# A hybrid encoder layer on eight cores: attention's values as the stationary side, weight buffers in token blocks, head gates by sigmoid

## The chip, the cores and the metric

One Trainium2 chip, eight of its cores. Each core computes the output rows of its own 128 of the 1024 tokens and recomputes for itself what it needs of the others; the cores exchange nothing. The metric is the time on the device of the slowest core, in microseconds.

## What is computed

One encoder layer in float32, with SEQ = D_MODEL = 1024. Three mixers share an input projection: neighbourhood attention (8 heads of 64), gated linear attention (GLA) and HGRN2, both in two directions.

```python
h = rmsnorm(x, norm1_w) * (1 + scale1) + shift1
p = h @ w_in                    # q, k, v of attention; GLA; HGRN2; three gates
s = einsum('bhrqd,bhrjkd->bhrqjk', qg, k_band) + bias   # masked by a -1e30 bias
o_na = softmax(s) @ v_band
o_gla = rmsnorm(gla(...), gla_norm_w) * silu(gla_g)     # head gates
o_hg  = rmsnorm(gla(...), hgrn_norm_w) * silu(hg_g)
merged = sum(sigmoid(gate_b) * (o_b @ w_proj_b) for b in (na, gla, hg))
x = x + gate1 * (merged @ w_out)
h = rmsnorm(x, norm2_w) * (1 + scale2) + shift2
x = x + gate2 * ((silu(h @ w_ffn_gate) * (h @ w_ffn_up)) @ w_ffn_down)
return rmsnorm(x, final_norm_w)
```

## The kernel before

**Split products.** Most weight products are made from two halves: a weight W (float32) is copied by ScalarE to a rounded high half HI (`high_part`, L998, 128 x 2048) and VectorE writes the rest as low half LO over the loaded buffer RAW (`low_part`, L549 to L554). TensorE adds three products, high x high, low x high, high x low (`split_product`, L599). Some weights (output projection, first up piece) are used unsplit.

**The weight stream.** The weights come in 79 pieces w0 to w78 of at most 1 MiB (`PIECES`, L56), with 24 pieces of the modulation (ada) between (`STREAM`, L104). Around the change: w10 is the last GLA value piece (`P_GV1`), w11 to w13 queries, w14 and w15 attention keys, w16 and w17 values (`LAST_HS` is w17), w18 and w19 queries, w20 to w23 head gates g, w24 to w35 branch gates, w36 to w41 the branch projections, w42 to w45 the output projection, w46 to w67 feed-forward up and w68 to w78 down. SyncE issues all loads in the stream's order (L467 to L542). A planner (L125 to L154) gives each its buffer: a ring of four (`RING`), and pairs that are free only for a part of the time (`JOINS`, L115): "spread" (two strided buffers in the token area after w17), "keys", "na", "bias", "gates". Ahead of a load SyncE waits until the buffer's last user is done, or, for a first use, for the event of its pair (L484 to L500). So w43 and w44 ("bias") wait for the unit of w35, the last gate. `SPLIT_AT` and `LOW_AT` say at which piece's turn the high and the low half of a later piece are made, `high_ahead` and `low_ahead` (L201 to L215) hold them back in critical stretches.

**The order of work.** Each engine runs one hand-written list over the pieces p in order. TensorE does the units of p and what is hung behind it; ScalarE makes high halves and empties the banks (`evacuate`); VectorE makes low halves and the elementwise work.

**Attention** (`attend`, L816 on TensorE, L1179 on ScalarE, L1605 on VectorE) is spread over ten steps k, behind the units of w20 to w29. Step k makes the scores of head k (128 own queries x 640 keys, L826), VectorE adds the bias and takes the maximum (L1613), ScalarE the exponential and its sum (L1184). A step later TensorE turns the five 128 x 128 tiles of weights (L769) and ScalarE copies them to NPT (L1166). Another step later TensorE multiplies them by the values:

```python
last = pe.matmul(PV[:, h * 64:(h + 1) * 64], NPT[h % 2][:, n * P:(n + 1) * P],
                 NV[:, n, h * 64:(h + 1) * 64], start=(n == 0), stop=(n == 4))
```

so NPT is the stationary side, and queries lie on the output's partitions. In the last step VectorE scales each head by the reciprocal of its sum (L1623). The result is turned like the other two branches' (`ot1`, four turns at piece `OT1_AT` = w34; `ot0`, eight turns at w32), evicted as high half OTH by ScalarE (L1203) and as low half OTL by VectorE (L1628), for the projections.

**Gates.** The head gates g stay raw in GG; behind step 9 ScalarE makes Silu of them (L1269) and Sigmoid of the first six branch gates (L1271), each with a table load; VectorE multiplies (`head_gates`, L1598). The eight attention biases of 320 KB come in pairs ahead of w21 to w24 (L515 to L519). Gate rows go to DRAM ahead of w26 and come back, spread over the partitions (G1, G2), ahead of w29 (L520 to L530).

**Projections** (w36 to w41) run on TensorE while VectorE multiplies each by its gate and adds (`merge`, L1635) and makes low halves. The output projection's pieces are multiplied in two halves (`out_half`); `residual` (L1647) then gives X1, whose turn (L759) leads to the second norm and the feed-forward stage.

## Time and profile before

| what | value |
|---|---|
| time, median of 3 runs (lowest to highest) | 566.25 us (566.25 to 566.46) |
| the profiled execution's own time | 568.86 us |
| its span, slowest core (core 1) | 567.1 us |
| spans of the eight cores | 560.8 to 567.1 us |
| PE busy | 539.7 us (95%) |
| DVE busy | 404.3 us (71%) |
| ACT busy | 329.8 us (58%) |
| read from HBM | 116.23 MB |
| DMA, share of the time of 16 engines | 61.9% |

PE is TensorE, PEld its weight loads, DVE VectorE, ACT ScalarE, POOL GpSimd, SP SyncE. All times count from the start of the span of core 1, unless another core is named. L606 is the line of `split_product`; a float32 product without halves shows as two records.

### The profile page before, as it was taken

How to read it: one execution, taken by the hardware profiler on the slowest of the kernel's cores; microseconds unless marked ns; L12 is line 12 of the kernel's file. 1: busy time of each engine (PE TensorE's matmuls, PEld its weight loads, DVE VectorE, ACT ScalarE, POOL GpSimd, SP SyncE). 2: the span in 40 equal slices, each digit the busy share in tenths (PEclk: the TensorE clock that was granted, in tenths of full speed). 3: DMA queues.
4: the chain of work that ended last, by engine and by line, in shares of the span. 5: the costliest groups of instructions: out<-in, count | busy, mean ns of one | idle time of the engine just before them, and what ended most of it. 6: DMA issues, size and time to landing. Idle time of an engine off the chain costs nothing.

```text
span 567.1 us, 9589 instructions; the slowest of 8 cores (560.8 to 567.1 us)
## 1 busy us (share of the span) xinstructions
PE 539.7 (95%) x3816; PEld 480.3 (85%) x3816; DVE 404.3 (71%) x632; ACT 329.8 (58%) x434; POOL 30.0 (5%) x32
## 2 busy tenths in 40 slices
PE   6699999999999999999999999999999979999995
PEld 4278898888858987989999998888987859999995
DVE  3587966999784663794856665655789458999894
ACT  5576734333225823846745246866995358888861
POOL 0000000000000000002545200000000000000000
PEclk9999999999999999999999999999999989999998
DMA  8997777251232405317202249999799999999920
GB/s 225 333 324 219 244 232 273 90 158 37 75 150 84 176 32 192 149 55 233 86 9 75 75 121 298 334 310 336 258 307 285 336 326 331 343 343 336 343 107 37
DMA packets 21795, 117.37 MB, mean 207 GB/s; under 512 B 2152, under 2 KB 6648, under 8 KB 8952
## 3 DMA queue, kind: packets, MB, share of 16 engines
q1 hardware_dynamic: 21752, 116.77, 61.9%
q8 instruction: 30, 0.49, 0.4%
q14 instruction: 13, 0.11, 0.1%
HBM read 116.23 MB, written 0.53 MB: 206 GB/s over the span
## 4 chain that ended last, share of the span: by engine, by line
PE 61%; DVE 14%; ACT 12%; DMA 8%; issue 3%; SPq 1%; ACTq 0%; DVEq 0%
PE BANK L606 42%; DMA RAW<-in_stream 8%; PE PG L625 4%; ACT HI L998 3%; DVE LO L553 2%; PE PM L769 2%; PE PG L782 2%; PE PG L826 2%; DVE RAW L1350 2%; DVE XB L1554 2%; PE PG L799 1%; PE BANK L680 1%; ACT XT L1034 1%; ACT HS L1031 1%; DVE HS L1399 1%
## 5 line engine op out<-in xcount | busy, mean ns | idle before, releaser
L553 DVE TENSOR_TENSOR LO<-RAW,HI 128x2048 fp32r<-128x2048 f32 x72 | 162.1, 2259 | 30.0 <-ACT HI L998 28.5
L606 PE MATMUL BANK<-HI,HS 128*128 128x256 f32 x880 | 162.3, 286 | 2.2 <-DVE LO L553 1.8
L998 ACT ACTIVATE HI<-RAW 128x2048 fp32r<-128x2048 f32 x72 | 136.0, 1892 | 28.0 <-DMA RAW<-in_stream 18.3
L606 PEld LDWEIGHTS BANK<-HI,HS 128*128 128x128 f32 x880 | 137.0, 192 | 4.7 <-DVE LO L553 2.2
L606 PE MATMUL BANK<-LO,HS 128*128 128x256 f32 x440 | 124.4, 283 | 0.0
L606 PE MATMUL BANK<-HS,HI 128*128 128x512 f32 (+1 forms) x384 | 110.5, 366 | 0.0
L606 PEld LDWEIGHTS BANK<-LO,HS 128*128 128x128 f32 x440 | 84.3, 192 | 0.0
L606 PEld LDWEIGHTS BANK<-HS,HI 128*128 128x128 f32 x384 | 69.7, 188 | 10.3 <-issue 0.2
L606 PE MATMUL BANK<-HS,LO 128*128 128x512 f32 (+1 forms) x192 | 69.6, 362 | 0.0
L1350 DVE CUSTOM_DVE_ANT_0 RAW<-RAW,CB 128x1024 f32<-128x1024 f32 x34 | 41.6, 1224 | 17.2 <-DMA RAW<-in_stream 16.2
L606 PE MATMUL BANK<-HI,H2H 128*128 128x256 f32 x168 | 48.7, 290 | 0.4 <-DVE H2L L1670 0.4
L606 PE MATMUL BANK<-LO,H2H 128*128 128x256 f32 x168 | 47.1, 280 | 0.0
L606 PE MATMUL BANK<-HI,H2L 128*128 128x256 f32 x168 | 47.0, 280 | 0.0
L573 POOL TENSOR_TENSOR XB<-PXO 128x384 f32<-128x384 f32 x28 | 29.8, 1093 | 285.3 <-DVE QD L1572 261.6
L606 PEld LDWEIGHTS BANK<-HS,LO 128*128 128x128 f32 x192 | 36.1, 188 | 4.7
L606 PEld LDWEIGHTS BANK<-HI,H2H 128*128 128x128 f32 x168 | 31.8, 189 | 0.8 <-issue 0.8
L606 PEld LDWEIGHTS BANK<-HI,H2L 128*128 128x128 f32 x168 | 31.8, 189 | 0.0
L606 PEld LDWEIGHTS BANK<-LO,H2H 128*128 128x128 f32 x168 | 31.6, 188 | 0.0
L1086 ACT ACTIVATE FB<-BANK 128x512 f32<-128x512 f32 x8 | 4.8, 599 | 29.3 <-PE BANK L606 15.3
L1466 DVE TENSOR_TENSOR_SCAN PX<-FB,CK 128x128 f32<-128x128 f32 x42 | 17.9, 425 | 5.2 <-ACT FB L1158 3.8
L1554 DVE TENSOR_TENSOR XB<-XB,K 128x384 f32<-128x384 f32 x14 | 12.1, 866 | 7.7 <-ACT XB L1177 7.5
L1067 ACT ACTIVATE V<-BANK 128x256 f32<-128x256 f32 x16 | 6.2, 385 | 19.4 <-PE BANK L606 16.6
(295 smaller groups left out, 821.1 us busy)
## 6 DMA issues: line engine op xcount, KB each, us to landing
RAW<-in_stream SPq DMA_DIRECT2D x100, 1024.0 KB, 10.7
XT<-in_xt SPq DMA_DIRECT2D x4, 1024.0 KB, 12.2
BIAS<-in_bias SPq DMA_DIRECT2D x8, 320.0 KB, 9.8
RAW<-in_stream SPq DMA_DIRECT2D x2, 512.0 KB, 6.4
G<-gate_rows SPq DMA_DIRECT2D x2, 512.0 KB, 12.0
CSTG<-in_cst SPq DMA_DIRECT2D x1, 640.0 KB, 7.4
XO<-in_xo SPq DMA_DIRECT2D x1, 512.0 KB, 11.7
NF<-in_nfin SPq DMA_DIRECT2D x1, 512.0 KB, 12.7
```

Of the source, the lines that this page charges most:

```text
L553: ins = engine.tensor_tensor(part(LO, k, *c), part(RAW, k, *c), high_cols(p, *c).bitcast(F32), ALU.subtract)
L573: tell(engine.tensor_tensor(level_half(l, d, half), v[:, :, :, c], r[:, :, :, c], ALU.subtract), diff_ready[d])
L606: last = pe.matmul(to, l, r, start=(begins and k == 0 and m == 0), stop=(ends and k == n - 1 and m == 2))
L625: last = pe.matmul(to, l[:, t, :], r, start=(t == 0 and m == 0), stop=(t == KF - 1 and m == 2))
L769: last = pe.transpose(PM[:, n * P:(n + 1) * P], src, IDENT)
L782: last = pe.matmul(PG[rows, d * P:(d + 1) * P], KDT[:, n, rows], (VA if d == 0 else V)[:, n, cols], start=(m == 0), stop=(m == len(ns) - 1))
L826: last = pe.matmul(PG[:, lo:hi], NQ[rows, k // 2, :], NK[rows, k // 2, lo:hi], start=True, stop=True)
L998: F(high_cols(p, 0, width), part(RAW, k, 0, width), ACT.Copy).then_inc(hi_done, 1)
L1067: ins = F(V[:, OTHER.index(pos), cols], to[:, 0:256], ACT.Copy)
L1350: step(dve.tensor_tensor_reduce(w, w, CB[:, :], 1.0, 0.0, ALU.mult, ALU.add, MOD[:, to:to + 1]))
L1466: step(dve.tensor_tensor_scan(PX[:, n, 1:], FB[:, pos * P:(pos + 1) * P], ONES, 1.0, ALU.mult, ALU.mult))
L1554: tell(tt(x, x, blocks(m[:, :, :], s)[:, :, :, c], ALU.mult), x_ready)
```

## The change

It has several parts that share buffers. Values: NV becomes the stationary side, NPT (now three buffers) streams, heads go in pairs to the two halves of PV's partitions; the reciprocals of the sums are widened (RA), turned by a product with the identity (`rb`) and multiplied onto PV, which already lies as the projection wants it, so the `ot1` turn goes. Gates: g times the head's output on VectorE in steps 5 and 6, Sigmoid on ScalarE, second product in `head_gates`; the branch gates' sigmoids are spread over three pieces. Buffers: a sixth pair "early" of strided buffers in token blocks 6 and 7, free after w10; gates and biases in strided token blocks; biases in three groups, ahead of w15 (three heads), w23 (two) and w25 (three); the gate rows' store moves to w32, their loads to w36. Semaphores: all low halves count on `w_low`; two of the shift sums' are joined.

```diff
-RAWS = RING + 10 + OPEN_SLOTS
-SPREAD = (RING, RING + 1)
+RAWS = RING + 12 + OPEN_SLOTS
+SPREAD = (RING, RING + 1, RING + 10, RING + 11)
...
-         ("gates", P_PR[-1], NP)]
+         ("gates", P_PR[-1], NP), ("early", P_GV1, P_GATE[-1])]
+UNTIL[RING + 10] = P_GATE[4]
...
+BIAS_IN = ((0, 1, 2), (3, 4), (5, 6, 7))
+BIAS_AT = [next(e for e in STREAM if SLOT[e] == k) for k in (RING + 11, RING, RING + 2)]
...
+        SGG = at("SGG", wk + 38912, [P, 2, HALF])
...
-        PAIRS = [at(f"PAIR{j}", chunk(15) if j == 7 else chunk(j) + 1024, [P, 2, 256]) for j in range(8)]
-        GATES, GG = PAIRS[0:6], PAIRS[6:8]
-        BIAS = [at(f"BIAS{h}", chunk(8 + h) if h < 7 else ss_at, [P, NAT]) for h in range(8)]
+        token = lambda j, b: hs_at + j * T * 4 + b * P * 4
+        GATES = [at(f"GATE{j}", token(2 * (j % 3), 1 if j < 3 else 6), [P, 2, T])[:, :, 0:256] for j in range(6)]
+        GG = [at(f"GG{j}", token(*((8, 4), (6, 1))[j]), [P, 2, T])[:, :, 0:256] for j in range(2)]
+        BIAS = [at(f"BIAS{h}", token(*((0, 0), (5, 0), (10, 0), (11, 4))[h]), [P, 5, T])[:, :, 0:P] for h in range(4)]
+        BIAS += [at(f"BIAS{4 + h}", o, [P, 5, P])[:, :, :] for h, o in enumerate((cb_at, vo_at, ss_at, ss_at + NAT * 4))]
...
+                    if name == "early":
+                        sp.wait_ge(unit_done, UNITS_TO[P_GV1])
...
-                        sp.wait_ge(pv_done, 8)
+                        sp.wait_ge(pv_done, 4)
...
-                if e == ("w", P_GATE[2]):
+                if e == ("w", P_GATE[8]):
...
-                if e == ("w", P_GATE[5]):
+                if e == ("w", P_PR[0]):
                     sp.wait_ge(gt_st, 16)
-                    sp.wait_ge(pm_done, PM_AT["oa"] + 1)
+                    sp.wait_ge(max_ready, 6)
...
-            ins.then_inc(w_dve[k], 1)
+            ins.then_inc(w_low, 1)
...
-                pe.wait_ge(w_dve[s], NTH_DVE[p])
+                pe.wait_ge(w_low, LOWS.index(p) + 1)
...
                     if p == P_PR[2]:
-                        pe.wait_ge(ot_lo, 2)
+                        pe.wait_ge(na_lo, 1)
...
-                if k >= 2:
-                    h = k - 2
-                    pe.wait_ge(pt_ready, h + 1)
+                if k == 9:
+                    take_pm("rb")
+                    pe.wait_ge(ra_ready, 1)
+                    for j in range(4):
+                        last = pe.matmul(PM[:, j * P:(j + 1) * P], RA[:, 2 * j:2 * j + 2, :].rearrange("p a b -> p (a b)"), IDENT,
+                                         start=True, stop=True)
+                    last.then_inc(pm_done, 1)
+                if k >= 3 and k % 2:
+                    j = (k - 3) // 2
+                    pe.wait_ge(pt_ready, 2 * j + 2)
                     for n in range(5):
-                        last = pe.matmul(PV[:, h * 64:(h + 1) * 64], NPT[h % 2][:, n * P:(n + 1) * P],
-                                         NV[:, n, h * 64:(h + 1) * 64], start=(n == 0), stop=(n == 4))
+                        for i in range(2):
+                            h = 2 * j + i
+                            last = pe.matmul(PV[ROWS[i], j * P:(j + 1) * P], NV[:, n, h * 64:(h + 1) * 64],
+                                             NPT[h % 3][:, n * P:(n + 1) * P], start=(n == 0), stop=(n == 4))
                     last.then_inc(pv_done, 1)
...
-                if p == OT1_AT:
-                    pe.wait_ge(ona_ready, 8)
-                    turn("ot1", [O[:, n, :] for n in range(8, 12)])
...
                 if p == NA_AT + NA_STEPS - 1:
+                    act.wait_ge(pv_done, 4)
                     for j in range(2):
-                        own(act, F(GG[j][:, :, :], GG[j][:, :, :], ACT.Silu), silu_ready)
-                    for j in range(GATES_RAW // 2):
-                        own(act, F(GATES[j][:, :, :], GATES[j][:, :, :], ACT.Sigmoid), sigm_ready)
+                        own(act, F(SGG[:, j, :].rearrange("p (a b) -> p a b", b=256), GG[j][:, :, :], ACT.Sigmoid), head_sigm)
+                if NA_AT + NA_STEPS <= p < NA_AT + NA_STEPS + GATES_RAW // 2:
+                    j = p - NA_AT - NA_STEPS
+                    own(act, F(GATES[j][:, :, :], GATES[j][:, :, :], ACT.Sigmoid), sigm_ready)
...
+            def head_values(j):
+                dve.wait_ge(g_ready, 4)
+                step(tt(head(j), head(j), GG[j][:, :, :], ALU.mult))
...
-                if k == 9:
+                if k == 8:
                     dve.wait_ge(p_exp, 8)
                     step(dve.reciprocal(SM[:, 24:32], SM[:, 24:32]))
-                    dve.wait_ge(pv_done, 8)
-                    for h in range(8):
-                        o = O[:, 8 + h // 2, (h % 2) * 64:(h % 2) * 64 + 64]
-                        own(dve, ts(o, PV[:, h * 64:(h + 1) * 64], SM[:, 24 + h:25 + h], None, ALU.mult), ona_ready)
+                    own(dve, dve.tensor_copy(RA[:, :, :], SM[:, 24:32].rearrange("p (h o) -> p h o", o=1).to_broadcast([P, 8, 64])), ra_ready)
+                if k == 9:
+                    dve.wait_ge(rb_ready, 1)
+                    dve.wait_ge(pv_done, 4)
+                    o = lambda ap: ap.rearrange("p (a b) -> p a b", b=P)
+                    step(tt(RB[:, :], RB[:, :], PV[:, :], ALU.mult))
+                    step(dve.tensor_copy(OTH[:, 8:12, :], o(RB[:, :])))
+                    tt(OTL[:, 8:12, :], o(RB[:, :]), OTH[:, 8:12, :].bitcast(F32), ALU.subtract).then_inc(na_lo, 1)
...
-                if p == NA_AT + NA_STEPS - 1:
+                if p in (NA_AT + 5, NA_AT + 6):
+                    head_values(p - NA_AT - 5)
+                if p == NA_AT + NA_STEPS:
                     head_gates()
```

## Rows read from the trace of the kernel before

**Rows 1.** The page: engine, busy us, share of the span, instructions.
```profile
PE 539.7 (95%) x3816; PEld 480.3 (85%) x3816; DVE 404.3 (71%) x632; ACT 329.8 (58%) x434; POOL 30.0 (5%) x32
```

**Rows 2.** The chain of waits, 386 to 392 us: start, us, what.
```profile
387.80 1.06 PE PV L835 x10
388.86 2.93 PE BANK L606 x24
```

**Rows 3.** Timeline of TensorE, 401 to 422 us: start, us, instruction, idle before.
```profile
402.12 1.22 PE L835 MATMUL PV<-NV,NPT 128*128 128x64 f32 x10
...
409.91 0.39 PE L606 MATMUL BANK<-HI,HS 128*128 128x256 f32 x1 [0.77 <-DVE LO L553]
...
419.52 0.60 PE L769 MATMUL PM<-CK,O 128*128 128x128 f32 x4
...
421.11 0.51 PE L606 MATMUL BANK<-HI,HS 128*128 128x256 f32 x2 [1.00 <-DVE LO L553]
```

**Rows 4.** Timeline of ScalarE, 394 to 418 us.
```profile
394.26 0.83 ACT L1184 ACTIVATE NS<-NS,SM 128x640 f32<-128x640 f32 x1 [1.94 <-DVE SM L1616]
...
403.42 1.28 ACT L1269 ACT_TABLE_LOAD   x1
...
406.03 1.28 ACT L1271 ACT_TABLE_LOAD   x1
...
416.34 1.03 ACT L1203 ACTIVATE OTH<-PM 128x1024 fp32r<-128x1024 f32 x1
```

**Rows 5.** Timeline of VectorE, 397 to 424 us.
```profile
398.05 4.49 DVE L553 TENSOR_TENSOR LO<-RAW,HI 128x2048 fp32r<-128x2048 f32 x2 [1.49 <-ACT HI L998]
...
418.77 4.49 DVE L553 TENSOR_TENSOR LO<-RAW,HI 128x2048 fp32r<-128x2048 f32 x2
423.18 0.68 DVE L1628 TENSOR_TENSOR OTL<-PM,OTH 128x512 fp32r<-128x512 f32 x1
```

**Rows 6.** Timeline of SyncE, two issues of the weight stream.
```profile
419.71 0.33 SPq L542 DMA_DIRECT2D RAW<-in_stream  x1
...
424.28 0.33 SPq L542 DMA_DIRECT2D RAW<-in_stream  x1
```

**Rows 7.** The chain of waits, 435 to 455 us.
```profile
438.45 11.78 DMA RAW<-in_stream
```

**Rows 8.** Timeline of TensorE: cores 1 (two), 6 (two) and 3.
```profile
457.22 0.52 PE L759 MATMUL PM<-CK,X 128*128 128x128 f32 x3 [2.50 <-DVE X L1657]
...
477.27 0.30 PE L769 MATMUL PM<-CK,U 128*128 128x128 f32 x1 [1.06 <-DVE UL L1628]
...
456.60 0.63 PE L759 MATMUL PM<-CK,X 128*128 128x128 f32 x4 [1.71 <-DVE X L1657]
...
474.97 0.30 PE L769 MATMUL PM<-CK,U 128*128 128x128 f32 x1 [1.06 <-DVE UL L1628]
...
457.65 0.66 PE L759 MATMUL PM<-CK,X 128*128 128x128 f32 x2 [2.41 <-DVE X L1657]
```

**Rows 9.** Core 1: stretch, PE, PEld, DVE, ACT, POOL busy, clock, DMA.
```profile
458.10:461.50 3.40, 3.40 (x9) 2.66 (x8) 0.47 (x3) 1.38 (x6) 0.00 (x0) 0.50 1.00 330
```

**Rows 10.** The cores: span, mean granted clock.
```profile
core 1: 567.1 us, clock 0.994
...
core 6: 564.5 us, clock 0.997
```

**Rows 11.** The chain of waits: states of one-head and two-head tiles.
```profile
159.43 2.23 PE PG L782 x20
...
251.87 2.40 PE PG L782 x40
```

**Rows 12.** Timeline of VectorE, 276 to 281 us.
```profile
277.68 2.28 DVE L553 TENSOR_TENSOR LO<-RAW,HI 128x2048 fp32r<-128x2048 f32 x1
```

**Rows 13.** Timeline of TensorE around the states of a two-head tile.
```profile
251.87 0.88 PE L782 MATMUL PG<-VA,KDT 128*64 128x128 f32 x12 [0.61 <-ACTq L1069]
...
254.20 0.50 PE L606 MATMUL BANK<-HI,HS 128*128 128x256 f32 x2
```

More of the change, by code:

```diff
@@ L163, in low_split @@
     return 0 if p in RAW_ONLY else COLS
-NTH_DVE = [sum(SLOT[("w", q)] == SLOT[("w", n)] and low_split(q) > 0 for q in range(1, n + 1)) for n in range(NP)]
+LOWS = [p for p in HIGHS if p]
 LOW_AT = [P_OUT[0] if n in P_UP[1:3] else min(a + 1, n) for n, a in enumerate(SPLIT_AT)]
@@ L172 @@
            + [f"s{h}" for h in range(8)] + ["rb2", "dn"])
-PM_USES = ([f"kd{c}" for c in range(6)] + ["qt", "oa", "nq", "gt"] + [f"pt{h}" for h in range(8)] + ["ot0", "ot1", "mt0", "mt1"]
+PM_USES = ([f"kd{c}" for c in range(6)] + ["qt", "oa", "nq", "gt"] + [f"pt{h}" for h in range(8)] + ["rb", "ot0", "mt0", "mt1"]
            + ["xt"] + [f"ut{i}" for i in range(KF)])
@@ L227, in build @@
         raw_ld = [sem(f"raw_ld{k}") for k in range(RAWS)]
-        w_dve = [sem(f"w_dve{k}") for k in range(RAWS - OPEN_SLOTS)]
+        w_low = sem("w_low")
         hi_done = sem("hi_done")
@@ L368, in build @@
         NV = at("NV", wk + 32768, [P, 5, HALF])
[L369 to L371 removed]
+        NS = [at(f"NS{k}", wk + k * 2560, [P, NAT]) for k in range(2)]
+        NPT = [at(f"NPT{k}", wk + (2 + k) * 2560, [P, NAT]) for k in range(3)]
+        O = at("O", wk + 14336, [P, 8, P])
+        RA = at("RA", wk + 18432, [P, 8, 64])
+        RB = at("RB", wk + 20480, [P, HALF])
+        SGG = at("SGG", wk + 38912, [P, 2, HALF])
         OTH = at("OTH", wk, [P, 12, P], F32R)
@@ L513, in _ @@
                                  ).then_inc(nw_ld, 16)
-                if e[0] == "w" and P_G[1] <= e[1] < P_G[1] + 4:
-                    j = e[1] - P_G[1]
-                    if j == 3:
-                        sp.wait_ge(pm_done, PM_AT["oa"] + 1)
-                    for h in (2 * j, 2 * j + 1):
-                        sp.dma_start(BIAS[h][:, :], bias[h]).then_inc(bias_ld[j], 16)
-                if e == ("w", P_GATE[2]):
+                if e == BIAS_AT[0]:
+                    sp.wait_ge(unit_done, UNITS_TO[P_GV1])
+                if e == BIAS_AT[1]:
+                    sp.wait_ge(unit_done, UNITS_TO[LAST_HS])
+                    sp.wait_ge(ada_used, NADA - len(ADA_PE))
+                if e == BIAS_AT[2]:
+                    sp.wait_ge(pm_done, PM_AT["oa"] + 1)
+                if e in BIAS_AT:
+                    for h in BIAS_IN[BIAS_AT.index(e)]:
+                        sp.dma_start(BIAS[h], bias[h].rearrange("p (a b) -> p a b", b=P)).then_inc(na_ld[BIAS_AT.index(e)], 16)
+                if e == ("w", P_GATE[8]):
                     sp.wait_ge(gt_ready, 1)
@@ L1607, in attend @@
                     dve.wait_ge(pg_done, PG_AT[f"s{k}"])
-                    if k % 2 == 0:
-                        dve.wait_ge(bias_ld[k // 2], 32)
+                    for j, heads in enumerate(BIAS_IN):
+                        if k == heads[0]:
+                            dve.wait_ge(na_ld[j], 16 * len(heads))
                     if k >= 2:
@@ L1612, in attend @@
                     m = k % 2
-                    step(dve.tensor_tensor_reduce(NS[m][:, :], PG[:, 0:NAT], BIAS[k][:, :], 1.0, -3.0e38, ALU.add, ALU.max,
+                    tiles = lambda ap: ap.rearrange("p (a b) -> p a b", b=P)
+                    step(dve.tensor_tensor_reduce(tiles(NS[m][:, :]), tiles(PG[:, 0:NAT]), BIAS[k], 1.0, -3.0e38, ALU.add, ALU.max,
                                                   SM[:, 16 + m:17 + m]))
@@ L1641, in merge @@
                 mg = MG[:, 4 * half:4 * half + 4, :].rearrange("p a b -> p (a b)")
-                step(tt(mg if b == 0 else TM[:, :], bank(p, 0)[:, :], GATES[2 * b + half].rearrange("p a b -> p (a b)"), ALU.mult))
+                pair = lambda ap: ap.rearrange("p (a b) -> p a b", b=256)
+                step(tt(pair(mg if b == 0 else TM[:, :]), pair(bank(p, 0)[:, :]), GATES[2 * b + half], ALU.mult))
                 dve.sem_inc(bank_free[ring_no(p, 0) % NBANK], 1)
```

54 lines of the change are left out of this document (24 added, 30 removed).

## The prediction

> **What bounds the kernel now.** The reading goes from the page's busy times to the chain of waits from 340 us on, then engine by engine through 394 to 478 us, all on core 1, the slowest. TensorE is busy for 95% of the span [rows 1], so only TensorE work that goes, or idle time of TensorE that goes, is worth anything. The change works between the last bidirectional stage and the feed-forward stage.
>
> In the attention stage TensorE does not wait: each of the ten steps has one 256-column projection unit of 2.93 us, then scores, the turn of a head's weights, and ten records of 1.06 us for its product with the values [rows 2]. These ten records are five products that stream 64 columns against a full 128 x 128 stationary side. Behind the stage TensorE waits twice for a low half on VectorE, 0.77 and 1.00 us, with the four turns of the attention output, 0.60 us, between [rows 3]. Those waits are ScalarE's doing: from the exponential of the last head (394.26) to the eviction OTH, which ends at 417.37, it has no wait worth the name, and two table loads of 1.28 us are in it, one for Silu and one for Sigmoid [rows 4]. Then VectorE subtracts and makes the low half of w35, the last gate piece (the first half of the row at 418.77), and only then TensorE goes on, at 421.11 [rows 3, 5]. Last comes the weight stream: w43, the output projection's second piece, may be asked for only when the last gate unit is done (424.28), and w48, the third up piece, lands at 450.23, 26 us and 6.5 MiB later [rows 6, 7]. Its two halves hold VectorE until 454.5, the residual is late, and TensorE stands still: 2.50 us on core 1, 1.71 on core 6, 2.41 on core 3 [rows 8].
>
> **The clock in this execution.** After its 2.5 us of idleness core 1 ran 3.4 us at a granted clock of 0.50, the lower level of 1.2 GHz [rows 9]. From the end of that idleness to the same turn of the feed-forward stage core 1 took 20.05 us; core 6, whose clock stayed up, took 18.37 [rows 8]. So the fall costs 1.7 us. Core 1 spans 567.1, core 6 564.5 [rows 10], and the profiled execution took 568.86, 1.8 us more than its span. Without a fall it would have taken 564.5 + 1.8 = 566.3, and the median of the runs shown is 566.25. I take the timed runs as having core 6's course, and lay the sum on 566.25.
>
> **Part 1, values as stationary side.** Eight products of 1.06 us go (8.5 us). In their place stand four pairs of heads, each with ten products of 64 stationary and 128 moving columns that alternate between the halves of the output's partitions. The trace holds this form: the states of a tile with two heads, 40 records in 2.40 us, against 20 records in 2.23 us for the full-width form [rows 11]. A product costs 0.12 us instead of 0.22, a pair 1.2, all four 4.8: 3.7 us saved. The bounds are 4.8 (as the states) and 8.8 (forty at full width); I take the first, as shape, order and type are the same.
>
> The reciprocals of the sums must now lie along the query columns: four full-width products with the identity, 0.9 us at 0.22 each; the four turns of 0.60 us go [rows 3, 11]. Net on TensorE: 3.7 - 0.3 = 3.4 us. The reciprocals and their widened copy come a step earlier on VectorE, behind the low half of w30. That ends at 400.3 less 2.9 (below), 397.4 [rows 5], the copy (estimate 0.7 us) near 398.3; TensorE asks for it when the last step's unit is done, 402.1 less 3.8 of left-out products plus what the third pair leaves, near 398.5 [rows 3]. The cover is thin: what is missing there is lost one for one. Behind attention VectorE gets one product, one copy and one subtraction of 512 columns, some 2 us, for eight small scalings and a subtraction of 0.68 us [rows 5].
>
> **Part 2, ScalarE.** Before the last head's exponential five single products (5.3 us) have given way to two pairs (2.4): it starts 2.9 us earlier. Silu becomes Sigmoid plus a product on VectorE, so one load of 1.28 us goes [rows 4]. Added are the eviction of the turned reciprocals (0.6 us for 512 columns, where OTH's 1024 took 1.03) and four more short waits of some 0.15 us, as the sigmoids now come one a step. Net nothing to -0.2. Its new wait for the last values product costs nothing, as that ends near 400.4 and ScalarE comes to it near 401.4; behind it stand the gates' sigmoids and w33's high half, whose unit is some 8 us away. OTH so ends near 414.3 (-3.1), and VectorE's low half of w35 near 418.0. TensorE, ahead by 3.4, is through w34 at 400.3 + 5 x 2.93 + 1.0 (the eight turns) = 416.0, and idles some 2.0 us in one place instead of 1.77 in two. **w35 moves by -3.1 us.** The head values' two products on VectorE, 0.7 us each, lie in steps 5 and 6, where low halves are ready over 3 us ahead; without that cover they would cost 1.4.
>
> **Part 3, projections.** VectorE paces them, with 2.3 us of low half and 1.4 of merging a piece. It loses the subtraction of 0.68 us at 423.18 [rows 5], ScalarE an eviction, and with that goes the 0.3 us that TensorE waits ahead of the last projection: -3.4 us.
>
> **Part 4, the stream.** Following the planner's lists: two more rooms in the token blocks, free after the second GLA value piece, and biases in three groups. Up to w42 pieces land earlier, which I cost at nothing: while attention runs the high halves follow TensorE's pace. The cover is six pieces and more between landing and use. The first bias group (0.9 MiB, now in pieces of 512 bytes) goes ahead of w15: at the stream's 3.1 us per MiB w15 lands near 263, at twice that price for the biases near 266, and its low half is made only at 277.68 [rows 12]. Nothing to 1 us; taken as nothing. The gate rows' two loads move behind w35, among loads that are early by then. For w43 to w48 the new rooms free nothing, since w43 still waits for w35's unit: -3.1. Only the queue ahead is emptier, as w42, issued at 419.71 behind others [rows 6], is now alone, though again five us ahead of w43. That is worth nothing to 3 us; I take 0.6, near nothing because w42 remains. w48 so lands near 446.5 (-3.7), and the residual, the turn at 457.22 and all behind them go with it: **-3.7 us**. Ahead of that turn 2.2 us of idleness stay on core 1, 1.4 on core 6. The feed-forward stage is paced by TensorE and VectorE and unchanged. The low-half semaphore, the strided tiles and the joined shift waits leave the same work: nothing; the shared semaphore counts in the order in which VectorE works anyway.
>
> The sum is 566.25 - 3.7 = **562.5**. The profiled execution would read that if no clock falls, and 565.2 (568.86 - 3.7) with the fall of before.
>
> **A rule against it.** At the change from the full form to the 64-column form the trace shows 0.61 us of idleness, put down to an eviction; on the way back the units start at 254.20, while the last state records still end [rows 13]. By these rows the change of form is free. The Trainium skill, TensorEngine Tiling, section Key Properties, says that changing the tiling mode drains TensorE; taken with the 0.61 us for each of eight changes the end would be 566.2 instead of 562.5. That is the last rival below.
>
> **The rivals.**
> 1. The pairs do not overlap, 8.8 us for four. TensorE loses 0.6 instead of gaining 3.4, the last exponential comes 1.0 us earlier, then ScalarE waits for the last product: w35 moves by -0.3, the last projection by -0.8, the end by -1.1: 565.2. Against it stands [rows 11]. Chance 0.08.
> 2. The clock falls in the new place. 1.71 us of idleness lowered nothing and 2.41 did [rows 8, 9]; the 2.0 ahead of w35 lie between. It costs 1.7 us, less some of the later idleness: 563.9. Chance 0.14.
> 3. The timed runs do hold the fall, and a shorter wait takes it away: 566.25 - 3.7 - 1.7 = 560.9. Against it, the sum of the spans above. Chance 0.10.
> 4. VectorE eats the saving behind attention: product, copy, subtraction, low halves and gates stand in one row from 400 to 408, and if they run 3 us over, OTH and w35 stay where they were: 566.1, no change. For it, VectorE's small reserve there; against it, 2 us replace 3. Chance 0.04.
> 5. Slower: drains at the eight changes of form. At 0.61 us each (4.9 us) attention ends 1.5 us later, the table load saved hides most, and the end is at 566.2. Above some 0.65 us each it is slower; at 0.9 us, 568.4. The way back [rows 13] speaks against it. Chance 0.06.
>
> The forecast has 0.58. **The range** reaches from 560.0 (rival 3, with 1 us more of emptier queue) to 565.4 (rival 1); rivals 4 and 5 are left out. A measurement of this kernel tells some 0.2%, 1.1 us, from no change. Faster by more are the forecast, rivals 2 and 3 and half of rival 1: 0.87 with roundings. Within it 0.06, slower 0.07.
>
> **What would show it.** 160 records on the values' line, in four bursts of 1.2 us; over 1.5 us each refutes part 1. The last exponential near 391.4; one table load between 400 and 405; one idle stretch of TensorE of 2 us near 416 to 418 instead of two; w43 issued near 421.2, w48 landed near 446.5, the residual's turn near 453.5. A clock of 1.00 throughout speaks for rival 3, 0.50 near 420 for rival 2. I am wrong if TensorE waits ahead of the reciprocals' turn, if a piece before w42 is waited for on landing, or if the end moves less than w35 does.

## The result, and the profile after

In the same series of runs the kernel before took 566.93 us and the changed kernel 565.35 (medians of 16 runs each): a ratio of 0.997, 95% interval 0.9957 to 0.9982, a gain of 1.7 us where 3.7 were forecast. Medians, here and below, are over all runs, some of which (584 to 610 us here) fell in a slower state of the chip that the ratios leave out. Three later series of the same kernel gave 0.9958 [0.9941, 0.9975], 0.997 [0.9955, 0.9985] and 0.9952 [0.9936, 0.9968]. The profiled execution took 566.04 us. Its spans first: cores 0 and 1, 2 and 3, 4 and 5, 6 and 7 come in unequal pairs. Below, the core of a pair that ends first is the leading one, the other the later one.

```profile
core 0: 562.9 us, clock 0.995
core 1: 557.2 us, clock 0.997
...
core 4: 562.4 us, clock 0.997
core 5: 556.8 us, clock 0.998
core 6: 564.3 us, clock 0.994
core 7: 556.8 us, clock 0.996
```

**Attention.** Timeline of TensorE, core 6, the slowest:

```profile
351.24 0.63 PE L783 MATMUL PM<-CK,NQTOK 128*128 128x128 f32 x4 [0.97 <-DVEq L1621]
...
391.55 1.31 PE L858 MATMUL PV<-NPT,NV 128*64 128x128 f32 x20
392.79 0.51 PE L620 MATMUL BANK<-HI,HS 128*128 128x256 f32 x2
...
399.19 1.05 PE L849 MATMUL PM<-CK,RA 128*128 128x128 f32 x8
400.17 1.31 PE L858 MATMUL PV<-NPT,NV 128*64 128x128 f32 x20
...
418.32 0.50 PE L620 MATMUL BANK<-HI,HS 128*128 128x256 f32 x2 [1.41 <-DVE LO L567]
```

Ten products of a pair take 1.31 us; the next projection unit starts as they end; the reciprocals' turn (1.05) waits for nothing; w35 starts at 418.32 after one idle stretch of 1.41, where there were 0.77 and 1.00 us [rows 3]. ScalarE has one table load instead of two and comes to OTH 2.8 us earlier than at 416.34 [rows 4]:

```profile
392.13 0.83 ACT L1206 ACTIVATE NS<-NS,SM 128x640 f32<-128x640 f32 x1 [0.82 <-DVE SM L1648]
...
402.01 1.28 ACT L1295 ACT_TABLE_LOAD   x1
...
413.55 1.02 ACT L1228 ACTIVATE OTH<-PM 128x1024 fp32r<-128x1024 f32 x1
```

w35 is 2.8 us earlier than at 421.11 [rows 3] by the clock of the trace. The turn at 351.24, in work that the change doesn't touch, stood at 350.64 on core 1 before (timeline of TensorE there), so 3.4 us are won from there on and 0.6 us had been lost ahead of it.

```profile
350.64 0.63 PE L769 MATMUL PM<-CK,NQTOK 128*128 128x128 f32 x4 [0.96 <-DVEq L1596]
```

**Where the 0.6 us went.** The chain of waits of core 6, 248 to 264 us, and TensorE there:

```profile
250.94 8.08 DMA RAW<-in_stream
...
259.04 1.93 ACT HI L1018
...
261.06 2.30 DVE LO L567
...
```

```profile
263.41 0.41 PE L620 MATMUL BANK<-HS,HI 128*128 128x320 f32 x1 [0.67 <-DVE LO L567]
```

This is w14, the first keys piece of attention: 8.08 us from issue to landing. Before, its high half started at 256.81 on core 1 (timeline of ScalarE), 5.5 us after the issue at 251.29, and nothing waited.

```profile
256.81 1.91 ACT L998 ACTIVATE HI<-RAW 128x2048 fp32r<-128x2048 f32 x1 [2.12 <-DMA RAW<-in_stream]
```

**The stream.** SyncE issues w43 at 421.48 on core 6 (timeline of SyncE), 2.8 us ahead of the 424.28 of [rows 6], and at 419.03 on core 7. The chain of waits of core 6, 435 to 455 us, then that of core 7 there:

```profile
435.51 12.37 DMA RAW<-in_stream
...
447.91 1.92 ACT HI L1018
...
449.85 2.29 DVE LO L567
...
454.31 0.44 DVE X L1694
...
454.88 0.63 PE PM L773 x4
```

```profile
433.06 8.99 DMA RAW<-in_stream
```

w48 lands at 447.88 on core 6 (450.23 before [rows 7]) but at 442.05 on core 7. High half, low half, two pieces of the residual, and only then the residual's turn. TensorE at this turn on cores 6, 4 and 7 of the changed kernel:

```profile
454.88 0.63 PE L773 MATMUL PM<-CK,X 128*128 128x128 f32 x4 [3.63 <-DVE X L1694]
...
454.63 0.63 PE L773 MATMUL PM<-CK,X 128*128 128x128 f32 x4 [2.72 <-DVE X L1694]
...
449.04 0.63 PE L773 MATMUL PM<-CK,X 128*128 128x128 f32 x4 [0.24 <-DVE X L1694]
```

Core 6 stands still for 3.63 us, longer than core 1 did before (2.50 [rows 8]); core 7 hardly at all. The turn is 2.3 us earlier on core 6 than on core 1 before. And the clock (stretches of cores 6 and 4; the last three columns are granted clock, DMA share and GB/s):

```profile
455.52:458.93 3.41, 3.41 (x9) 2.67 (x9) 0.30 (x2) 1.54 (x6) 0.00 (x0) 0.50 0.98 322
...
455.20:458.60 3.40, 3.40 (x29) 2.41 (x27) 1.64 (x6) 2.04 (x8) 0.00 (x0) 1.00 0.96 330
```

Core 6 runs 3.4 us at 0.50, the level of 1.2 GHz, as core 1 did before [rows 9]; core 4, after 2.72 us of idleness, doesn't.

Where the two cores of a pair part shows in two stretches, first on core 6, then on core 7, with one of core 1 of the kernel before at the same place behind them:

```profile
421.50:424.00 2.50, 2.50 (x12) 2.02 (x11) 2.50 (x2) 2.31 (x3) 0.00 (x0) 1.00 0.10 20
427.00:442.00 15.00, 15.00 (x69) 12.30 (x68) 11.46 (x12) 2.84 (x3) 0.00 (x0) 1.00 0.99 318
...
421.50:424.00 2.50, 2.50 (x13) 2.00 (x12) 2.35 (x3) 2.44 (x4) 0.00 (x0) 1.00 0.97 393
427.00:442.00 15.00, 15.00 (x72) 12.55 (x71) 10.31 (x10) 2.99 (x3) 0.00 (x0) 1.00 1.00 321
...
424.30:426.80 2.50, 2.50 (x12) 2.02 (x11) 2.50 (x2) 2.33 (x3) 0.00 (x0) 1.00 0.98 210
```

From 427 us on the two cores move the same, 318 and 321 GB/s. They part ahead of it. On core 6 w42 (asked for at 416.94) took 4.7 us and landed just as w43 was asked for, so the queue was empty, and for 2.5 us it moved 20 GB/s; core 7, which asked 2.45 us earlier and had its own gap (105 GB/s from 419.0 to 421.5) behind it, moved 393. Before, w42 was still under way at this place, and core 1 moved 210. The Trainium skill, HBM Reference, section Specifications (TRN2), says that the two cores of a domain share its bandwidth, about 358 GB/s each when both stream. The rows from 427 us on agree that the shares are equal, at 318 and 321.

Over the profiles of the changed kernel (this one and those of a0, e0 and g0) the time from w43's issue to w48's landing was 25.5 us in the mean on later cores and 23.6 on leading ones. In the two profiles with the stream of before (before and e3) it was 25.5 and 24.1.

**The spans of all runs.** Only spans of cores with a mean granted clock of 0.997 or more are averaged here, so that falls of the clock stand apart.

| series | before, later / leading | changed, later / leading |
|---|---|---|
| of a0 to a3 | 563.6 / 560.7 | 561.5 / 556.7 |
| of e0 to b2 | 563.8 / 560.8 | 561.8 / 557.2 |
| of g0 to g2 | 564.0 / 561.0 | 561.8 / 557.4 |

Leading cores gained 3.6 to 4.0 us, later ones 2.0 to 2.2, and the time is that of the slowest core. In the first of these series later cores with a mean clock of 0.994 or 0.995 ended at 565.7 before and 563.3 after, some 2 us above the others: the price of one fall. Over these three series a mean clock of 0.995 or less was seen on 58 of 228 later cores before and on 41 of 112 of the changed kernel. With four later cores in each run, most runs of either kernel hold a fall.

### The profile page after: what moved, and what is told of

It is laid out like the page before. It is cut to its first block, busy times and chain, and to the rows that moved or that the text cites. A ratio compares the mean times of both kernels' runs of the same rounds, so it can differ in the third digit from the quotient of the medians.

```text
span 564.3 us, 9599 instructions; the slowest of 8 cores (556.8 to 564.3 us)
## 1 busy us (share of the span) xinstructions
PE 534.9 (95%) x3820; PEld 475.1 (84%) x3820; DVE 405.4 (72%) x629; ACT 328.9 (58%) x433; POOL 30.5 (5%) x32
## 4 chain that ended last, share of the span: by engine, by line
PE 59%; DVE 14%; ACT 12%; DMA 10%; issue 3%; SPq 1%; ACTq 0%; DVEq 0%
PE BANK L620 41%; DMA RAW<-in_stream 10%; PE PG L639 4%; ACT HI L1018 3%; DVE LO L567 3%; PE PM L783 2%; PE PG L840 2%; DVE RAW L1375 2%; PE PG L796 2%; DVE XB L1579 2%; PE PG L813 1%; PE BANK L694 1%; ACT XT L1054 1%; ACT HS L1051 1%; DVE HS L1424 1%
```

## The experiments

Ratios are to the kernel before on the same chip; "later" and "leading" are means as above.

**1. The changed kernel again, and each late landing taken alone.**

> The changed kernel as it is, so that the others have it beside them on one chip. It should stand at about 0.997 of the kernel before. Theory A (two places lose part of the gain, both on the core of a pair that is behind): first products of w14 late by 0.5 to 1.2 us on the slow cores, w43 to w48 taking 26 us there as before, idleness of 2.1 to 3.6 us ahead of the residual's turn. Rival B (it is the clock alone): spans differ between cores by what a stretch at 0.50 costs, 1.7 us, and by nothing else.

565.19 us, ratio 0.9958 [0.9941, 0.9975]; 561.5 later, 556.7 leading.

The edits of a1, then of a2 (a3 has both):

```
                 if e == BIAS_AT[0]:
...
+                    sp.wait_ge(raw_ld[slot_of(P_NK[0])], 16 * NTH_LOAD[("w", P_NK[0])])
...
+                if e == ("w", P_UP[3]):
+                    sp.wait_ge(raw_ld[slot_of(P_UP[2])], 16 * NTH_LOAD[("w", P_UP[2])])
```

> SyncE waits for w14's landing before it issues the first bias group and w15. If the biases share the transfer engines with w14 (theory A), w14 lands 5.5 us after its issue again instead of 8.1, the idleness of TensorE ahead of w14's products (0.5 to 1.2 us on cores 0, 3, 4 and 6) goes, and the slow cores end 0.5 to 1.2 us earlier: about 0.998 of the changed kernel. If w14 is late for another reason (its strided room with 1 KB rows, the other core of the pair), it still takes about 8 us and nothing moves.

568.11 us, ratio 1.0012 [0.9995, 1.0029]: slower than the changed kernel. The wait ahead of w14's products is gone, but w15 now stands behind the held biases, and the chain of waits shows it take their place (w14, then w15):

```profile
250.81 7.04 DMA RAW<-in_stream
...
259.88 9.67 DMA RAW<-in_stream
...
272.79 2.58 PE PG L809 x9
```

w14 still took 7.04 us with nothing issued behind it. And w15's cover, which the prediction priced at "nothing to 1 us", is used up at once: ScalarE takes its high half in order, and the base scores at 272.79 wait for work behind it. TensorE idles 2.1 to 3.8 us there on the four later cores and 1.0 to 1.2 on three of the leading ones.

> SyncE waits for w48's landing before it issues w49. If w48 is late because w49 to w51, issued 5 us behind it, share the engines with it (theory A), w48 lands some 2 us earlier on the slow cores (9 to 10 us after its issue instead of 12.4), the idleness ahead of the residual's turn falls by as much, below 2 us, and with it most falls of the clock: 1.5 to 3 us off the slowest core. If only the HBM shared by the two cores limits (rival C), w48 lands as before on the slow core, at most 1 us earlier. The feed-forward stage has 10 us of reserve at its start and should not wait.

565.1 us, ratio 0.9952 [0.9935, 0.997], as without the wait. The row of w48 is 11.07 us on the profiled core instead of 12.03, and the idleness ahead of the turn there is 1.64 us instead of 2.95. On later cores w48 landed 24.6 us after w43's issue, 25.4 in a0: less than 1 us earlier, as rival C has it, and not the 2 us of theory A. No later core in 28 had a clock of 0.995 or less, but the mean of those at 0.997 and more was 562.0.

> Both waits together. Under theory A the gains add: slowest core at 560 to 561.5, some 0.992 of the kernel before, which is what the prediction asked for. Under the rivals it stands where the better of the two alone stands.

567.66 us, ratio 1.0002 [0.9987, 1.0016]: a1's new wait again. Holding transfers back is no cure here.

**2. The form of the values product.**

```
-                    for n in range(5):
-                        for i in range(2):
+                    for i in range(2):
+                        for n in range(5):
```

> In each pair of heads the ten values products are issued head after head (five into the upper half of the output's partitions, then five into the lower) instead of alternating. Theory A (the two halves of the array work side by side when the products alternate, so that a pair takes 1.2 us): without alternation nothing overlaps, a product of 128 columns takes 0.22 us as the full-width ones do, a pair takes 2.2 us, TensorE loses 1.0 us four times, the last exponential comes some 3 us later than in the changed kernel, w35 starts 2 to 3.5 us later, and the ratio is 0.999 to 1.003. Rival B (a product of 64 stationary columns takes 0.12 us by itself): the pair stays at 1.2 us and nothing changes, 0.996.

569.28 us, ratio 1.001 [0.9993, 1.0027]; 564.1 later, 559.8 leading. One pair on TensorE:

```profile
395.92 2.02 PE L858 MATMUL PV<-NPT,NV 128*64 128x128 f32 x20
```

2.02 us for the same 20 records that take 1.31 when the products alternate between the halves. So the halves do work side by side, but only in alternation: in turn a pair costs nearly the 2.2 us of rival 1, and the gain is gone.

**3. ScalarE's table load.** Silu kept for the head gates, the two products `head_values` left to Silu.

```
-own(act, F(SGG[:, j, :].rearrange("p (a b) -> p a b", b=256), GG[j][:, :, :], ACT.Sigmoid), head_sigm)
+own(act, F(SGG[:, j, :].rearrange("p (a b) -> p a b", b=256), GG[j][:, :, :], ACT.Silu), head_sigm)
-                if p in (NA_AT + 5, NA_AT + 6):
-                    head_values(p - NA_AT - 5)
```

> The changed kernel with Silu for the head gates instead of Sigmoid and a product: ScalarE has one more load of a table behind the last head (the load for Silu, then the one for Sigmoid) and VectorE two products of 0.7 us less in steps 5 and 6. Theory A (ScalarE's row from the last exponential to OTH sets the start of w35, as predicted): w35 and the end come 1.2 us later on all cores, idleness ahead of w35 2.6 us instead of 1.4, and if the clock falls there some 1.7 us more; ratio 0.998 to 1.000. Rival B (VectorE's row sets it, by its product, copy and subtraction behind attention and the head gates): nothing moves, or less than 0.5 us, ratio 0.996 to 0.997.

569.51 us, ratio 1.0041 [1.0023, 1.006]. The second load, and TensorE ahead of w35:

```profile
409.53 1.28 ACT L1154 ACT_TABLE_LOAD   x1
```

```profile
422.69 0.50 PE L620 MATMUL BANK<-HI,HS 128*128 128x256 f32 x2 [2.80 <-DVE LO L567]
```

1.4 us more idleness ahead of w35 (2.80), and leading cores whose clock held near 558.3 us, 1.1 later than the changed kernel's: ScalarE's row sets w35, as forecast. The time is longer than the 0.998 to 1.000 that was expected, and the rest is clock: 25 of 28 later and 17 of 28 leading cores had a mean of 0.995 or less. TensorE ahead of w35 on cores 3 and 2, then two stretches behind the two waits of core 3 (the second is the residual's turn, 3.62 us), and the first on core 2:

```profile
419.93 0.80 PE L620 MATMUL BANK<-HI,HS 128*128 128x256 f32 x2 [2.81 <-DVE LO L567]
...
417.24 0.50 PE L620 MATMUL BANK<-HI,HS 128*128 128x256 f32 x2 [2.81 <-DVE LO L567]
...
420.00:423.50 3.50, 3.50 (x18) 3.50 (x19) 3.50 (x2) 2.66 (x3) 0.00 (x0) 0.58 0.35 145
457.90:461.40 3.50, 3.50 (x11) 2.96 (x12) 0.73 (x2) 1.99 (x8) 0.00 (x0) 0.50 1.02 318
...
417.30:420.80 3.50, 3.50 (x27) 3.40 (x28) 3.50 (x2) 3.06 (x4) 0.00 (x0) 1.00 0.35 145
```

Rival 2 was a real mechanism: behind 2.81 us at this place the clock fell on core 3 and held on core 2, and behind the changed kernel's 1.41 it held.

**4. What the fall at the residual's turn costs.**

```
                 if p == P_OUT[2]:
+                    for _ in range(8):
+                        pe.matmul(PG[:, 0:P], ONES, IDENT, start=True, stop=True)
                     take_pm("xt")
```

> Eight products of 128 x 128 with the identity, into bank space whose content is not used, are put on TensorE just ahead of the residual's turn, where it stands idle for 1.6 to 3 us in the later core of each pair. Theory A (falls of the clock behind this idleness cost about 2 us in some of the later cores and so in the slowest of the eight): 8 products take about 1.8 us of the idleness (0.22 us each), so that no stretch of over 1.5 us is left, the clock stays at 1.00, the later cores all end near 561.4 us, and the ratio falls from 0.996 to about 0.993 (1.5 to 2 us). Theory B (what is left there is only waiting, and the fall comes from elsewhere): spans and ratio as without the products, 0.996; later cores with a mean clock of 0.994 keep ending near 563.3. On the leading cores, which do not wait there, the products cost up to 1.8 us, which does not show in the time.

565.33 us, ratio 0.9942 [0.9923, 0.9962], in a series where before had 564.4 later and 561.9 leading. On core 4:

```profile
452.80 1.95 PE L986 MATMUL PG<-CK 128*128 128x128 f32 x16
455.59 0.63 PE L773 MATMUL PM<-CK,X 128*128 128x128 f32 x4 [0.84 <-DVE X L1696]
```

None of 24 later cores had a clock of 0.995 or less, where 41 of 112 of the changed kernel had. The mean of those at 0.997 and more was 562.5, and the slowest core averaged 563.4, 3.0 below the same series' before (1.3 to 2.7 with the changed kernel in its three series). The ratio is short of the 0.993 that was expected and its interval overlaps those of the changed kernel, so the time alone doesn't show the gain. The falls come from this idleness; what the waiting itself costs stays.

**5. Is it the transfer that holds the turn?** Of the residual's input only 64 of 1024 columns are loaded and used for all.

```
-sp.dma_start(XO[:, :], xo).then_inc(late_ld, 16)
+sp.dma_start(XO[:, 0:64], xo[:, 0:64]).then_inc(late_ld, 16)
```

> This kernel leaves out most of the load of the residual's input: 64 of its 1024 columns are loaded and used for all, so 0.47 MiB of the 6.5 MiB between the issue of w43 and the landing of w48 is not moved on any core (the output is another one). Theory A (from the issue of w43 to the landing of w48 the two cores of a pair share one rate, and the landing of w48 sets the residual's turn on the later core): 2 x 0.47 MiB less for the pair, at its 1.6 to 1.7 us per MiB of w48's row on either core (3.1 to 3.4 us per MiB and core), brings w48 1.5 us earlier on the later core, its residual's turn and end go with it, and the ratio is 0.993 to 0.994 (0.996 without). Rival B (the residual's turn waits for VectorE's work on the low halves and the merging, not for the landing): w48 lands earlier, but turn and end stay, 0.996.

564.01 us, ratio 0.9919 [0.9897, 0.9941]; 561.0 later, 1.5 us below experiment 4's in the same series. On later cores w48 landed 23.4 to 24.6 us after w43's issue instead of some 26 in experiment 4, 2 us earlier where 1.5 were expected. Less traffic moves the landing, and the landing moves the end.

**6. The landing of w48 taken off the turn's way.**

```
-LOW_AT = [P_OUT[0] if n in P_UP[1:3] else min(a + 1, n) for n, a in enumerate(SPLIT_AT)]
+LOW_AT = [P_OUT[0] if n == P_UP[1] else P_OUT[3] if n == P_UP[2] else min(a + 1, n) for n, a in enumerate(SPLIT_AT)]
-        return P_UP[2] - P_OUT[0] if p == P_OUT[0] else 0
+        return P_UP[1] - P_OUT[0] if p == P_OUT[0] else P_UP[2] - p if p == P_OUT[3] else 0
```

> The changed kernel once more, as the measure for the three others on the same chip. By every theory as before: ratio 0.996, later cores of a pair near 2.1 us below those of the kernel before, leading cores near 4 us below; idleness of 1.6 to 3 us ahead of the residual's turn on the later cores, near none on the leading ones.

566.18 us, 0.997 [0.9955, 0.9985]; 561.8 later, 557.2 leading.

> VectorE makes the low half of w48 ahead of the last piece of the residual (where it waits 3 us for TensorE anyway) instead of ahead of the first; nothing else is moved. Theory A (on the later core of each pair the landing of w48, about 26 us after the issue of w43, sets the residual's turn, and that is where the change's gain is lost): the turn no longer waits for w48, the idleness ahead of it falls from 1.6 to 3 us to under 1 us, no clock falls there, later cores end 1.5 to 2.5 us earlier while leading cores stay, and the ratio is 0.991 to 0.993. Rival B (the turn then waits for something just as late, the merging or w47, or the low half of w48 is missed by its unit): the idleness moves to another place and the ratio is 0.996.

562.66 us, 0.9915 [0.9896, 0.9934]; 559.7 later, 556.5 leading (again in the next series, as f0: 562.0 us, 0.9924 [0.9909, 0.9939]; 559.7 and 556.4). VectorE of core 3, a later core:

```profile
451.83 0.43 DVE L1694 TENSOR_TENSOR X<-X,XO 128x256 f32<-128x256 f32 x1
452.29 2.29 DVE L567 TENSOR_TENSOR LO<-RAW,HI 128x2048 fp32r<-128x2048 f32 x1
454.50 0.42 DVE L1691 TENSOR_TENSOR X<-PV,G 128x256 f32<-128x256 f32 x1
```

The low half of w48 fits between two pieces of the residual, where VectorE had waited for TensorE; the turn on this core starts at 451.00 without a wait. 2.1 us for later cores, 0.7 for leading ones: rival B of the expectation is out.

> The kernel before with the same move of w48's low half, and nothing of the change. Theory A (the change is worth its 3 to 3.7 us on every core as long as no landing stands in the way): this kernel gains on the kernel before by 1.5 to 2.5 us (its later cores idle 1.7 to 2.5 us there as well), ratio 0.996 to 0.997, and the changed kernel with this move is below it by about 3 us (0.5 to 0.6%), not by 2. Rival B (the change is worth only 2 us on the later cores for reasons of its own): the distance between the two kernels with the move is 2 us or less. Rival C (before the change the landing was not what the turn waited for): this kernel stays at 1.000.

564.69 us, 0.9951 [0.9937, 0.9965]; 562.4 later, 560.5 leading. The landing already cost the kernel before 1.3 us on its later cores. Between the two kernels with the move there are 3.9 us on leading cores but 2.7 on later ones and 2.0 in the time, where Theory A asked for 3: w48 was one of two losses.

**7. The other loss, w14.** First the neighbours behind it: biases away, then w15 held too (`P_NK[1]` is w15).

The first line below is in c1, f1 and f2, the other two in f1 and f2; f1 has experiment 6's edit as well.

```
+BIAS_AT[0] = ("w", P_NQ[1])
...
+                if e == ("w", P_NK[1]):
+                    sp.wait_ge(raw_ld[slot_of(P_NK[0])], 16 * NTH_LOAD[("w", P_NK[0])])
```

> The first bias group (heads 0 to 2) is issued ahead of w19, where the transfer engines stand idle from about 285 us on, instead of ahead of w15; nothing else changes. Theory A (the biases delay w14 and w15 on the later core of each pair, and TensorE's 0.5 to 1.2 us ahead of the products of w14 are theirs): w14 lands 5.5 to 6.5 us after its issue instead of 8, TensorE does not wait there, and later cores end 0.5 to 1.0 us earlier: ratio to the kernel before 0.9940 to 0.9955 where the changed kernel stood at 0.9958. Rival B (the delay of w14 comes from w15, issued just as close behind it, or from the other core of the pair): w14 still lands 7 us and more after its issue, the idleness stays at 0.5 us and more, and the ratio is 0.996. Rival C (the time won is given back ahead of the residual's turn, as the landing of w48 sets the end on later cores): the idleness ahead of w14 goes, that ahead of the residual's turn grows by the same, and the ratio is 0.996.

567.22 us, 0.9983 [0.9961, 1.0005]; 562.6 later, against a before of 564.4. w14 took 8.52 us on the profiled core and TensorE still waited up to 1.3: w15 had merely moved up behind it. Rival B.

> As the kernel run beside it (low half of w48 moved), and in addition w15 is asked for only when w14 has landed, with the first bias group moved from ahead of w15 to ahead of w19. Theory A (what the later cores still lack, 0.4 to 1.9 us ahead of the products of w14, comes from w15 and the biases, issued some 4 us behind w14 where the kernel before issued w15 6 us behind it): w14 lands 5 to 6 us after its issue on the later cores, w15 lands near 262 to 264, TensorE waits for neither, later cores end 0.6 to 1.2 us earlier (558.5 to 559.1), leading cores stay, ratio near 0.990. Rival B (w14 lands late because the leading core of the pair moves its own w14 and w15 then, whatever stands behind it on the later core): w14 still lands 7 us and more after its issue, nothing is gained, or w15 becomes late itself and later cores end up to 2 us later.

561.47 us, 0.9917 [0.9896, 0.9938]; 558.8 later, 556.5 leading.

> The changed kernel, with w15 asked for only when w14 has landed and the first bias group ahead of w19, but the low half of w48 where the change has it. Theory A (w48's landing sets the end of the later cores, so that time won ahead of it comes back only as far as the issue of w43 moves): w43 is issued 0.6 to 1.2 us earlier on the later cores and w48 lands as much earlier, or less where the pair shares its rate; ratio 0.994 to 0.996 against 0.9958 to 0.997 for the changed kernel. Rival B (w14 is not relieved): 0.997.

564.57 us, 0.9955 [0.9937, 0.9973]; 560.3 later, 556.4 leading. On later cores this is Theory A, 1.0 us in either kernel: f1 is 1.0 below f0, and f2 is 3.1 below its own before where the changed kernel was 2.0 to 2.2 below. The ratios are too close to show it. In the profiled execution of f2 TensorE waits for w14 on no core. But with nothing of its own core beside it w14 still took 7.93 us on one later core (chain of waits, core 5 of f1), and 6.9 on leading core 0. The packets of that load, core 0 of before and core 0 of f1 (transfers while w14 was under way):

```profile
DMA packets 137, 1.04 MB, mean 208 GB/s; under 512 B 10, under 2 KB 10, under 8 KB 10
```

```profile
DMA packets 1041, 1.07 MB, mean 154 GB/s; under 512 B 16, under 2 KB 1040, under 8 KB 1040
```

The new room lies in token blocks, so w14 is written in rows of 1 KiB instead of 8, and takes 6.9 us instead of 5.0. So the last pair of kernels takes the new rooms away (first bias group ahead of w19), g2 with experiment 6's edit as well:

```
-RAWS = RING + 12 + OPEN_SLOTS
+RAWS = RING + 10 + OPEN_SLOTS
-SPREAD = (RING, RING + 1, RING + 10, RING + 11)
+SPREAD = (RING, RING + 1)
...
-         ("gates", P_PR[-1], NP), ("early", P_GV1, P_GATE[-1])]
+         ("gates", P_PR[-1], NP)]
...
-BIAS_AT = [next(e for e in STREAM if SLOT[e] == k) for k in (RING + 11, RING, RING + 2)]
+BIAS_AT = [("w", P_NQ[1])] + [next(e for e in STREAM if SLOT[e] == k) for k in (RING, RING + 2)]
...
```

> The changed kernel once more, as the measure for the two others on the same chip: ratio 0.996 to 0.997, later cores without a fall of the clock near 561.5 us, leading cores near 557 us; w14 lands 6.9 us after its issue on leading cores and 8 to 9 us on later ones, with 0.5 to 1.9 us of idleness ahead of its products on the later ones.

565.55 us, 0.9952 [0.9936, 0.9968]; 561.8 later, 557.4 leading.

> The changed kernel without the two new rooms in the token blocks (w14 and w15 go to the plain rooms that the kernel before gave them, in rows of 8 KiB, and w15 is issued some 6 us behind w14 again), with the first bias group ahead of w19. Theory A (the rooms in token blocks slow w14 by themselves: the load has 1040 packets of 1 KiB in place of 137 and took 6.9 us on a leading core with nothing beside it, where the kernel before took 5.0): w14 lands 5 us after its issue on leading cores and 5 to 6 us on later ones, TensorE does not wait ahead of its products, later cores end 0.7 to 1.3 us earlier (560.2 to 560.8), w48's landing still sets the residual's turn there, ratio 0.994 to 0.996. Rival B (w14 is slow because of what is issued behind it, whatever its rows): with w15 6 us behind it is relieved too, but a leading core keeps 6.5 us and more. Rival C (the new rooms are needed: w14 to w24 become late without them): idleness of 1 us and more at a piece between w16 and w24, ratio 0.998 and above.

564.14 us, 0.9923 [0.9897, 0.9949]; 560.1 later, 557.9 leading. w14 landed 4.9 to 5.4 us after its issue on all eight cores, and no core waited for it: Theory A, with 1.7 us on later cores where 0.7 to 1.3 were expected. Ahead of the residual's turn both cores of a pair now idle, 0.9 to 2.4 us, and the leading ones lost 0.5.

> As the kernel beside it (no rooms in token blocks, first bias group ahead of w19), with the low half of w48 behind the residual's first three pieces as well. Theory A (the two losses of the later cores are w14's landing and w48's landing, and nothing else): no idleness at either place, later cores end 4.5 to 5 us below the kernel before (558.5 to 559 against 563.5), leading cores near 556.4, time 560.5 to 561.5 us, ratio 0.990 to 0.992. Rival B (something else holds the later cores): they stay at 559.7 us as with the low half alone.

560.93 us, 0.9878 [0.9852, 0.9903]; 558.4 later, 556.7 leading. The packets while w14 was under way, and a later core's turn, core 5:

```profile
DMA packets 145, 1.07 MB, mean 213 GB/s; under 512 B 16, under 2 KB 16, under 8 KB 16
```

```profile
450.49 0.60 PE L771 MATMUL PM<-CK,X 128*128 128x128 f32 x4
```

Both waits are gone, and this is the fastest of all kernels here: 5.6 us below its own before on later cores and 4.3 on leading ones. Less what the same low-half edit gave the kernel before (e3: 1.3 and 0.4), that leaves 4.2 and 4.0 us (from unrounded means).

## Why the prediction was wrong

**Part 1, right in mechanism.** A pair takes 1.31 us, not 1.2, the reciprocals' turn 1.05, not 0.9: 0.6 us less than forecast over the stage. The thin cover of that turn held. There are 20 records a pair, 80 in all: the 160 of the text were a miscount. No form change showed a drain (391.55 + 1.31 = 392.86, the next unit at 392.79), so rival 5 fell. The Trainium skill, TensorEngine Tiling, section Key Properties, has a drain at each change of tiling mode; these rows show none.

**Part 2, right.** w35 came 3.4 us earlier measured from the turn at 351.24, forecast 3.1; the idleness ahead of it was 1.4 us in one place, forecast 2.0, and the clock stayed up. Experiment 3 shows that ScalarE's row sets it.

**Part 3, right as far as the runs show:** w43 was issued as much earlier as w35 started, 2.8 us, and the leading cores, on which TensorE doesn't wait for w14 and less for w48, ended 3.6 to 4.0 earlier.

**Part 4 is the step that failed, twice.** First, "Up to w42 pieces land earlier, which I cost at nothing." I priced w15 behind the biases and never w14, the first piece in the new rooms. It lands later: rows of 1 KiB (5.0 to 6.9 us), then the neighbour w15 and the other core (8 to 9 us on later cores), and TensorE waits 0.5 to 1.2 us on the later cores of the changed kernel. The prediction's own sign of being wrong, a piece before w42 that is waited for on landing, is this one. Going from e1 to g2, each against its own before, the rooms are worth 5.6 - 4.0 = 1.5 us of unrounded means on later cores (1.8 from f0).

Second, "w48 so lands near 446.5 (-3.7)", of which 0.6 us were for the emptier queue. w48 came 2.3 us earlier in the profile. The sum took the stream of core 1 as a series of its own, and it is one of a pair's two. From w43's issue to w48's landing the 0.6 us came on leading cores only, 24.1 to 23.6; on later cores it was 25.5 before and after. An emptier queue there meant 2.5 us with 20 GB/s, while the leading core already moved 393. Removing the dependence gave 2.1 us after against 1.3 before on later cores, so 0.75 of the gain (unrounded; 0.5 with f0) was lost at this landing.

4.2 less 1.5 less 0.75 is the 2.0 that later cores kept. That sum closes by construction, as all its terms are differences of the same means; the runs behind it are the evidence, e1 and g2 above all. So without the new rooms and with w48's low half out of the way the change is worth what was forecast, and a little more. As it stands the later core of each pair lost half of it at the two landings, and the time is its time.

**The base.** I took the timed runs as free of falls and argued that from one sum. Most runs of either kernel hold one, so rival 3's premise was true, but its outcome not: falls on later cores went from 58 of 228 to 41 of 112 instead of going away, and on core 6 TensorE idled 3.63 us ahead of the turn. The measured 565.35 lies just inside the range only because rival 1 set its upper end at 565.4, and experiment 2 shows that rival 1 did not happen: that is luck. Rival 4 fell: VectorE's row ran from 398.13 to 403.81 as planned and idled 0.83 us in it.

What stays open: why a core is later than its partner, with the roles changing from run to run; how w14's time on later cores divides between the core's own w15 and the partner's traffic; and where 0.5 to 0.9 us of what the rooms cost arose, as f1 and f2, in which w15 is held back and the rooms stay, gained only 1.0. That the gap behind w42 is the reason for the unequal landings of w48 is read from the rows and was not tested alone.

## What to carry to other kernels

Price every transfer on the later core of a pair and with the partner asking earlier too: of 3.6 to 4.0 us that the leading cores gained the later ones kept 2.0 to 2.2, and the slowest core sets the time. A new room for a transfer has a form as well as a place; look at its packets. An emptier queue isn't yet a faster one: see whether it runs dry. And before shortening work ahead of a landing, ask which engine's order makes the landing matter: moving one low half behind three pieces of the residual gave later cores 2.1 us, as much as the change itself.

## What the runs showed of the hardware

- Two cores of a pair with the same program moved 318 and 321 GB/s side by side for 15 us. Ahead of that, while the queue of one stood empty (20 GB/s for 2.5 us), the other moved 393.
- One MiB with nothing else of its own core under way took 6.9 us in 1040 packets and 5.0 in 137.
- Products of 128 x 64 in alternation between the halves of the output's partitions took 1.31 us for ten, in turn 2.02.
- The granted clock fell behind idleness of 2.14 (core 0 of the changed kernel, 0.56 over the 3.4 us behind it), 2.50, 2.81 and 3.63 us on some cores, and stayed at 1.00 behind 2.34, 2.72 and 2.81 on others. One fall cost a core some 2 us.
